# Scoring two attention heads as a pair, on the two halves of TensorE's rows

**Trace summary.** The page is one execution under the profiler, slowest core; times in us unless marked ns, Lnnn a source line. Parts: engine busy times, 40 slices in busy tenths (PEclk is TensorE's granted clock), DMA queues, the critical chain, the costliest instruction groups (busy, mean ns, idle before and its releaser), DMA issues.

```text
span 670.1 us, 7155 instructions; the slowest of 8 cores (661.3 to 670.1 us)
## 1 busy us (share of the span) xinstructions
PE 528.1 (79%) x2446; PEld 346.8 (52%) x2446; DVE 405.1 (60%) x902; ACT 296.3 (44%) x641; POOL 201.8 (30%) x154
## 2 busy tenths in 40 slices
PE   6999999999998938767767867767767866966674
PEld 6998889988898823323323323323323322422254
DVE  4964568644442388648549649548649557634377
ACT  5731735543246543542543542542542543533354
POOL 0000032050016834334434334333333335532200
PEclk8999999999999968997997998998997979999988
DMA  8943043430199989999999999999999999999981
GB/s 228 306 142 122 18 170 103 149 104 1 38 292 304 310 279 313 343 336 341 331 326 345 327 338 339 320 342 342 333 340 335 332 336 338 337 334 329 353 291 63
DMA packets 33494, 178.10 MB, mean 266 GB/s; under 512 B 3873, under 2 KB 10546, under 8 KB 13362
## 3 DMA queue, kind: packets, MB, share of 16 engines
q0 software_dynamic: 18432, 134.23, 59.2%
q1 hardware_dynamic: 14882, 43.29, 20.2%
q10 hardware_dynamic: 144, 0.14, 0.1%
HBM read 176.72 MB, written 0.52 MB: 265 GB/s over the span
## 4 chain that ended last, share of the span: by engine, by line
PE 43%; DMA 35%; DVE 12%; ACT 6%; issue 2%; POOL 1%; SPq 0%; DVEq 0%; POOLq 0%; ACTq 0%
DMA x_rows<-in_experts,x_expert 30%; PE ps L1679 12%; PE ps L958 7%; PE ps L967 5%; DVE x_rows L1570 5%; PE ps L986 3%; PE ps L1158 3%; DMA big_raw<-in_w_chunks 2%; PE ps L1146 2%; PE ps L1253 2%; DMA m_late_raw<-in_w_chunks 1%; DVE big L194 1%; DMA big_raw<-in_xT 1%; PE ps L1124 1%; PE ps L1651 1%
## 5 line engine op out<-in xcount | busy, mean ns | idle before, releaser
L1679 PE MATMUL ps<-x_rows,x_diag 128*128 128x512 f32 x508 | 264.7, 649 | 102.7 <-ACT x_diag L1413 101.2
L1570 DVE CUSTOM_DVE_ANT_0 x_rows<-x_rows,xg 128x1024 f32<-128x1024 f32 x128 | 156.1, 1225 | 140.4 <-DMA x_rows<-in_experts,x_expert 140.0
L1372 POOL DMA_INDIRECT x_rows<-in_experts,x_expert x128 | 151.9, 1187 | 246.3 <-PE ps L1679 234.6
L1679 PEld LDWEIGHTS ps<-x_rows,x_diag 128*128 128x128 f32 x508 | 93.4, 203 | 228.9 <-ACT x_diag L1413 154.7
L1404 ACT ACTIVATE x_acts<-x_dots,s_norm 128x1 f32<-128x1 f32 x128 | 37.7, 294 | 216.0 <-DVE x_dots L1570 215.3
L958 PE MATMUL ps<-w_H,big 128*128 128x256 f32 x320 | 61.1, 286 | 0.0
L1413 ACT ACTIVATE x_diag<-s_ident,x_weight 128x128 f32<-128x128 f32 x127 | 51.0, 401 | 4.2
L1651 PE MATMUL ps<-big,hT 128*128 128x256 f32 x152 | 52.5, 429 | 0.2 <-issue 0.2
L958 PEld LDWEIGHTS ps<-w_H,big 128*128 128x128 f32 x320 | 50.8, 191 | 0.7 <-issue 0.6
L958 PE MATMUL ps<-w_L,big 128*128 128x256 f32 x160 | 45.2, 283 | 0.0
L1407 ACT ACTIVATE x_weight<-x_gate,x_acts 128x1 f32<-128x1 f32 x128 | 37.7, 294 | 4.2
(11 more groups left out here) (299 smaller groups left out, 826.8 us busy)
## 6 DMA issues: line engine op xcount, KB each, us to landing
w_L_raw<-in_w_chunks SPq DMA_DIRECT2D x13, 1024.0 KB, 7.8
big_raw<-in_w_chunks SPq DMA_DIRECT2D x8, 1024.0 KB, 10.7
big_raw<-in_xT SPq DMA_DIRECT2D x7, 512.0 KB, 13.0
big_raw<-in_x_before SPq DMA_DIRECT2D x6, 512.0 KB, 4.4
w_H_raw<-in_w_chunks SPq DMA_DIRECT2D x3, 1024.0 KB, 7.0
m_late_raw<-in_w_chunks SPq DMA_DIRECT2D x2, 1024.0 KB, 10.8
x_rows<-in_experts,x_expert POOLq DMA_INDIRECT x128
m_k_raw<-in_w_chunks SPq DMA_DIRECT2D x1, 1024.0 KB, 10.6
```

The source lines that it names most:

```text
L1372: nc.gpsimd.indirect_dma_start(rows[i % RING][:], None, a["experts"], bass.IndirectOffsetOnAxis(ap=expert[:, i:i + 1], axis=0))\
L1570: V.tensor_tensor_reduce(out=u, in0=u, in1=xg[:], scale=1.0, scalar=0.0, op0=ALU.mult, op1=ALU.add, accum_out=dots[:, i:i + 1]).then_inc(m ...
L1679: last = mm(ps[:, 4 + half, :], diag[i % DIAG][:], rows[i % RING][:, D + half * BANK:D + (half + 1) * BANK], start=(i == 0), stop=(i == LA ...
```

**Old kernel.**

| what | value |
|---|---|
| median of 3 runs | 689.74 us (669.08 to 690.7) |
| the profiled execution's own time | 671.87 us |
| its span on the slowest core (core 3) | 670.1 us |
| TensorE, VectorE, ScalarE busy, of the span | 528.1 us, 405.1 us, 296.3 us |
| TensorE busy, 127 to 154 us | 27.00 of 27.00 us, granted clock 1.00 |
| TensorE busy, 154 to 172 us | 18.00 of 18.00 us, granted clock 1.00 |
| TensorE busy, 172 to 202 us | 30.00 of 30.00 us, granted clock 1.00 |
| chain that ended last | TensorE 43%, DMA 35%, VectorE 12%, ScalarE 6% |

**Task.**

```python
for window, dilation in ((128, 1), (512, 4), (2048, 16)):
    scores = where(mask, q @ k.T * 64 ** -0.5, -inf)
    lse = logsumexp(scores); o = exp(scores - lse) @ v
o = sum(softmax(lses)[i] * outs[i])
...
x = x + concat(gla, o) @ w_out
x = x + peer(rms_norm(x))          # 128 experts gathered per token
x = x + (p @ w_ple) * sigmoid(rms_norm(x) @ w_gate)
return rms_norm(x)
```

**Change tried.** The two heads of a pair are scored in one call, four matmuls in place of two calls of two. The even head's 768 scores take bank 3 and the first half of bank 4, the odd head's the second half of bank 4 and bank 5. The last matmul, which shares bank 4 with one of the odd head, waits for that one on a new semaphore. Both maxima of a pair wait for all four matmuls. Mixing writes to columns 256 to 319 of bank 7, beside the turned probabilities, and turning now waits until the mixed result of the head before has been read.

```diff
+        def score_place(h):
+
+            return ps[:, 3:6, :].rearrange("p b c -> p (b c)")[:, (h % 2) * KEYTOK:(h % 2 + 1) * KEYTOK]
...
             def maximum(h):
-                dve.wait_ge(m["scored"], h + 1)
+                dve.wait_ge(m["scored"], 2 * (h // 2) + 2)
                 if h >= 2:
                     dve.wait_ge(m["pT_done"], h - 1)
                 steps(V.tensor_tensor_reduce(
-                    out=probs[h % 2], in0=ps[:, 4:6, :].rearrange("p b c -> p (b c)")[:, 0:KEYTOK], in1=bias,
+                    out=probs[h % 2], in0=score_place(h), in1=bias,
...
-                TS(cat[:, GW + h * AD:GW + (h + 1) * AD], ps[:, 3, 0:AD],
+                TS(cat[:, GW + h * AD:GW + (h + 1) * AD], ps[:, 7, CW:CW + AD],
...
-            def score(h):
-                if h:
-                    pe.wait_ge(m["topped"], h)
+            def score(i):
+                if i:
+                    pe.wait_ge(m["topped"], 2 * i)
                 else:
                     pe.wait_ge(m["attn_ready"], NCHUNK * GH)
                     pe.wait_ge(m["k_ready"], AP_)
-                i, rows = h // 2, slice((h % 2) * AD, (h % 2 + 1) * AD)
-                mm(ps[:, 4, :], qT[rows, i, :], kT[rows, i, 0:BANK], start=True, stop=True)
-                mm(ps[:, 5, 0:KEYTOK - BANK], qT[rows, i, :], kT[rows, i, BANK:KEYTOK], start=True, stop=True)\
+
+
+                low, high = (slice(j * AD, (j + 1) * AD) for j in range(2))
+                half = KEYTOK - BANK
+                mm(ps[:, 3, :], qT[low, i, :], kT[low, i, 0:BANK], start=True, stop=True)
+                mm(ps[:, 4, half:BANK], qT[high, i, :], kT[high, i, 0:half], start=True, stop=True)\
+                    .then_inc(m["high_begun"], 1)
+                mm(ps[:, 5, :], qT[high, i, :], kT[high, i, half:KEYTOK], start=True, stop=True).then_inc(m["scored"], 1)
+                pe.wait_ge(m["high_begun"], i + 1)
+                mm(ps[:, 4, 0:half], qT[low, i, :], kT[low, i, BANK:KEYTOK], start=True, stop=True)\
                     .then_inc(m["scored"], 1)
...
             def turn(h):
                 pe.wait_ge(m["exped"], h + 1)
                 if h:
                     pe.wait_ge(m["pT_ready"], h)
+                    pe.wait_ge(m["mixed_read"], h)
...
-                    last = mm(ps[:, 3, 0:AD], probsT[h % 2][:, t, :], v_att[:, t, h * AD:(h + 1) * AD],
+                    last = mm(ps[:, 7, CW:CW + AD], probsT[h % 2][:, t, :], v_att[:, t, h * AD:(h + 1) * AD],
...
-                    if h < AH:
-                        score(h)
+                    if h < AH and h % 2 == 0:
+                        score(h // 2)
```

More of the change, by code:

```diff
@@ L356, in mix_stage @@
                  "cum_ready dq_ready qexp kexp qd_ready kd_ready sufexp kend_ready unit_done unit_copied intra_done "
-                 "attn_zero attn_ready opened kx_done kx_hi kx_lo xb_hi xb_lo kend_hi kend_lo state_done state_ready scored topped exped "
+                 "attn_zero attn_ready opened kx_done kx_hi kx_lo xb_hi xb_lo kend_hi kend_lo state_done state_ready high_begun scored topped exped "
                  "pT_done pT_ready mixed mixed_read o_done o_summed o_ready cat_done catT_hi "
```

**Forecast.** TensorE was taken to bound 127 to 202 us; 3.8 us won by overlapping scores less 0.4 us at turning head 1 made minus 3.4 us, for 686 us, range 663 to 689.

**Outcome.** The kernel now needs 0.5% less time.

The changed kernel takes 667.24 us, the median of 6 runs (666.16 to 691.38); the kernel before takes 680.04 us, the median of 6 (669.08 to 690.9). Both have runs that are some 15 to 25 us longer (in those of the changed kernel, cores of one die or of both got a lower TensorE clock), and without those the ratio is 0.995, with a 95% interval of 0.9927 to 0.9972. Of some 670 us that is 3.4 us less (1.9 to 4.9). The profiled execution took 667.51 us.

What follows compares the result with a forecast made beforehand.

Steps and rivals of the forecast that it cites:

- the stated time: Whole kernel: 686 us, range 663 to 689, with chance 0.95 of a change within 2%.
- the saving: Whole kernel: minus 3.4 us, from 3.8 us won by overlap in scoring and 0.4 us given back at turning head 1.
- TensorE bounds the stretch, so what its stream loses is time won: Attention, 127 to 202 us: TensorE is busy throughout at full granted clock, so time its stream loses is won.
- The halves overlap in part: Scoring: records on rows 0 to 63 and 64 to 127 partly share time, 0.95 us a pair, 3.8 us in all.
- Turning head 1 waits 0.4 us for VectorE's long subtraction: Head 1's turning: the 4.51 us subtraction holds its maximum and exponential to 139.3 us, giving 0.4 us back.
- The new wait of turning on the mixed result has time to spare: Turning in attention: its new wait on the mixed result has over 1.5 us to spare.
- What follows moves along: Behind attention: the last mixing releases the weight transfer the chain goes on with, so what follows moves along.

**Why the stated time was wrong, and the saving right only because two misses cancelled.**

The main cause of the outcome is that matmuls on rows 0 to 63 and on rows 64 to 127 of TensorE run at the same time. With all four matmuls of a pair of heads on rows 0 to 63 and nothing else changed, a pair took 2.78 us in place of 1.82, the attention stretch (from the first scoring record to the last mixing record) 74.00 us in place of 70.15, and the kernel 1.0003 (0.9987 to 1.002) of its time before, where the change gave 0.995 (0.9927 to 0.9972).

Three steps of the prediction failed. The stated time started from the wrong level of the kernel before, 690 us and not 670. In the saving, the changes between weights on 64 and on 128 rows stood at nothing and are worth 1.5 us; and what follows the attention was to move along in full, and lost 1.4 us of the 4.65 us. Step by step:

- *TensorE bounds the stretch, so what its stream loses is time won.* Right for the stretch: it was busy without a gap from 127 to 202 us, and 74.80 us became 70.15 us on all eight cores.
- *The halves overlap in part, a pair takes 2.0 us in place of 2.98, which gives 3.8 us.* The mechanism was right, and so was the size of the overlap alone, 0.96 us a pair (2.78 to 1.82) or 3.85 us in all (74.00 to 70.15). The pair is shorter than forecast, 1.82 us, since without overlap it takes 2.78 us and not 2.98 (see the next step). The order was wrong: the forecast let the odd head's first matmul wait for the second record of the even head's first; the trace has both heads' first records start together, at 144.85 us. The forecast's 0.48 and 0.27 us for a record are the distances of the starts in the trace; 1.49 us split by size would be 0.50 and 0.25. The Trainium skill says in "TensorEngine Tiling (Array Packing)", Key Properties, that different tiles can execute weight loads and matmuls in parallel, and the trace agrees. For a small dimension of 64 or less its Overview has up to 2 times; here it is 2.78 / 1.82 = 1.53 times for the pair, the last matmul of which starts only at 146.04 us.
- *Not in the forecast: changing between weights on 64 and on 128 rows.* With the rows all the same, pairing alone took the stretch from 74.80 to 74.00 us. A score matmul of 512 columns takes 1.05 us behind one on 128 rows and 0.86 behind one on 64; mixing takes 1.48 us behind scoring and 1.29 behind the other units. Four changes each way in place of eight save 1.5 us, which the forecast put at nothing. The Trainium skill states on the same page, under Key Properties, that changing the tiling mode drains TensorE. The trace agrees that a change costs time, 0.19 us each way here; that the draining takes it, no run shows.
- *Turning head 1 waits 0.4 us for VectorE's long subtraction.* The wait came where forecast, and was longer. Lines of the changed kernel's timeline and of its list of waits:

```profile
134.48 4.51 DVE L194 TENSOR_TENSOR w_L<-w_L_raw,w_H 128x2048 fp32r<-128x2048 f32 x1
...
140.10 0.94 ACT L621 ACTIVATE m_late_raw<-m_late_raw,m_low 128x768 f32<-128x768 f32 x1 [2.19 <-DVE m_low L851]
...
141.18 0.88 PE L1147 MATMUL ps<-s_ident,m_late_raw 128*128 128x128 f32 x6 [0.53 <-ACT m_late_raw L621]
```

```profile
PEld ps L1147 <- ACT m_late_raw L621: 0.7, 1, 0.7
PE ps L1147 <- ACT m_late_raw L621: 0.5, 1, 0.5
```

  The exponential ended at 141.14 us, and turning could have started at 140.49 (the unit ahead of it ends there) and did at 141.18; the unit behind it started at 141.81 and not at 141.07, so 0.74 us. The forecast left the subtraction where it was; it starts 0.33 us later, counted from the first scoring (134.48 - 127.95 = 6.53 us, and 132.76 - 126.56 = 6.20 before), since turning head 0 now comes behind both heads' scores. The sum of the stretch is then 3.85 + 1.5 - 0.74 = 4.6 us, for 4.65 measured. The forecast had 3.4.
- *The new wait of turning on the mixed result has time to spare.* Right: mixing in bank 7 with that wait, alone in the kernel before, left the stretch at 74.8 us on every core.
- *What follows moves along.* This step failed. It read the last mixing as what releases the weight transfer, since the chain went that way. But the queue that issues it had been ready only 0.23 us earlier on the slowest core (0.83 us in the mean over the eight). That queue starts on a run of transfers when the last unit of the linear-attention state frees its buffers (at 180.15 us before, at 178.23 after, which is 53.6 and 50.3 us behind the first scoring), and its seven transfers of 1 MB then take 21.3 us before and 21.9 after. The last pair is scored only behind that point (at 178.83 us), so the start of the queue moved by 3.3 us on every core, not by 4.65. The mean from the last mixing to the first gathered product grew from 45.05 to 46.46 us: 0.89 us by the later issue, 0.51 by a longer transfer and 0.37 in the products behind it, less 0.36 between landing and first product. With pairs 1 to 3 scored over 64 columns in each place, when the stretch was 67.36 us, it grew to 48.50, and there the larger part, 1.12 of 2.04 us, lay in those products: TensorE had waited longer for the weights (3.0 us in the mean, 2.1 after the change, 1.0 before), and its granted clock fell to 0.5 on seven of eight cores.
- *Minus 3.4 us in all.* Measured was 0.995, or 3.4 us of 670. The two misses, 1.25 us too little in the stretch and 1.4 us too little lost behind it, cancelled: that the saving came out is luck.
- *686 us, range 663 to 689, 0.95 for a change within 2%.* The time, 667.24 us, lies in the range, and the change is within 2%. But the stated time was 19 us too high, and above the 680.04 us that the kernel before then took in the median. The step that failed was to subtract the saving from the level near 690 us, that of two of the first three times, as the likeliest. Of six times the kernel before had three at 669.1 to 670.3 us and three at 689.7 to 690.9 us; the changed kernel had four at 666.2 to 667.5 us, one at 683.27 and one at 691.38. From 670 us the same 3.4 us would have given 666.6.

**What to carry to other kernels.**

Where a contraction uses 64 rows and two such matmuls are at hand, put their operands on rows 0 to 63 and 64 to 127, those that overlap into different PSUM banks (as here; one bank wasn't tried), and issue them next to each other (here low, high, high, low): it made 2.78 us of fp32 matmuls into 1.82. Even without overlap, gather matmuls on 64 rows, since each change to 128 rows and back cost about 0.4 us together here. Before the saving is carried to the end, look at what else is nearly as late at the point where the stage hands on: a queue that was ready only 0.8 us before the chain, in the mean, took over on seven of eight cores. And a wait that grows there can cost more than its length: with a longer wait for weights, the products behind it ran in part at half the granted clock.

**What was not expected of the hardware.**

- Two fp32 matmuls on different rows that follow each other in the program start within 0.01 us of each other, although the first of them has a second record of its own still to come, which starts 0.53 us later.
- Going from weights on 128 rows to weights on 64 costs about 0.19 us (1.05 against 0.86 us for 512 columns), and back as much (1.48 against 1.29 us for mixing).
- The pair doesn't reach the 1.49 us of one head: its fourth matmul starts at 146.04 us, 0.65 us after the third started. The list of waits puts 1.9 us in four times on its weight load, up to 0.5 us each, behind the odd head's first matmul, whose semaphore it waits for. In each of the four pairs the load starts 0.04 us after that semaphore is raised (at 145.998 us in this pair). The semaphore is raised 0.45 us after its own matmul's last record ends (145.549), and 0.03 us after the end of the even head's first matmul (145.968), which stands ahead of it in the program; with all four on rows 0 to 63 it came 0.01 us after its own. What the pair would take without the wait wasn't tried.
- The clock of TensorE behind a wait: the products that need the awaited weights took 13.7 to 13.9 us at granted clock 1.00, and 15.1 to 16.5 us where it fell to 0.5 in part. In the kernel before, TensorE had idled 0.7 to 2.2 us just ahead of them, and the clock fell on one core of eight; in the changed kernel 0.7 to 3.6 us, and it fell on two; with pairs 1 to 3 short 2.0 to 4.0 us, and it fell on seven. The length of the idle time doesn't settle it alone: one core kept the clock behind 3.4 us, and one lost it behind 2.0 us.
